# Expert stage of a hybrid encoder layer: tokens as the stationary operand, only real rows moved

## The chip, the core and the metric

The kernel runs on one core of a Trainium2 chip. The metric is the device time of one execution in microseconds (us). The engines are TensorE (PE in the profile; its weight loads, PEld, are shown apart), VectorE (DVE), ScalarE (ACT), GpSimd (POOL) and SyncE (SP, which only issues transfers). They run their own instruction streams and meet at semaphores.

## The reference, cut to what matters

One encoder layer over 768 tokens of 1024 features in fp32: norm, one input projection, a recurrent branch and latent attention, output projection, then a mixture of experts and a final norm. The expert part is what changes:

```python
# per token: the best of 4 groups, then the best 2 of its 8 experts (32 experts in all)
for e in range(N_EXPERTS):                      # 32
    h = silu(t @ w_gate[e]) * (t @ w_up[e])     # 1024 -> 256, twice
    out = out + gates[:, e:e+1] * (h @ w_down[e])   # 256 -> 1024
```

A gate is zero for all but two experts of a token, so there are 1536 (token, expert) rows. By the reference's router on its own inputs an expert gets 15 to 138 of them, 48 on average; expert 24 gets 100 and expert 25 gets 138, all others fewer.

## The kernel before

The work up to the router: the columns of `w_in` come in tiles of 128 (`load_w`, line 351, on the SP queue; each waits until the tile two before it has been split). POOL splits a tile into two parts (`split`, lines 496 and 498), and PE multiplies the tokens by it (line 648), in chunks of 256 and 512 tokens. Between these products stand the gate products of the recurrent branch (lines 611 and 614), whose scans run on DVE (lines 1376 to 1391) behind square roots on ACT (line 993). Between the sixth and the seventh `w_in` tile SP issues one more transfer: it writes zeros over the last 17 blocks of `expert_rows` in DRAM (line 378), 6800 KB, once POOL has set a tile of zeros (line 509). Those are read, times a gate, only where a block was not computed; ACT waits for it later (`ys_init`).

The expert stage: DVE ranks the rows of each expert, cuts them into blocks of `WB = 100` places (one per expert, more where an expert has more rows), and PE turns one-hot matrices into `idx`, the token of each place (line 817). An expert's second block comes after the 32 first ones, so with 138 rows as the maximum there are 33 blocks. `each_block` runs a step per block, six to a round, as each of the six weight slots (gate, up and down weights, 1 MB each) has its own place. The order on PE in a block is written out:

1. Gate and up products (line 854): 32 matmuls. A 128x128 piece of the weights is the stationary operand, the 100 tokens stream past it, and the result has the 256 hidden units across partitions.
2. `turn_rows` (line 831): 8 transposes of the next block's token rows, which POOL gathered from `xn_rows` (line 570, one block ahead); DVE copies them to `xT` (line 1567), of which there are two.
3. The down product (line 867): the hidden rows (`hT`, 128x100) are stationary, and the down weights stream in pieces of 512 columns into two of four banks.

ACT computes the tanh of silu (line 1138), DVE the two products after it (lines 1577 and 1582), ACT copies the result out (line 1143) and issues its store to `expert_rows` itself (line 1147), all 100 rows of a block. Both hidden halves `f` wait like this; PE meets the second one's `hh` only ahead of the second half of the down product. SP reloads a slot when its products are done (`load_next`, lines 451 to 454).

The end: POOL gathers each token's two rows out of `expert_rows` with 12 indirect transfers (line 585), after all stores have landed; PE adds one of them, times its gate, onto the residual row (lines 884 and 894), DVE adds the other (line 1596), then come the final norm (lines 1154 to 1606) and the store (line 475). The residual rows come into buffers of their own during the last blocks.

## Time and profile before

| | |
|---|---|
| median of 3 runs | 863.91 us (857.26 to 866.99) |
| span of the profiled execution | 860.8 us |
| mean granted TensorE clock | 0.958 of full |
| PE busy | 789.8 us (92%) |
| PE weight loads busy | 620.9 us (72%) |
| DVE, ACT, POOL busy | 393.6, 273.6, 166.6 us |
| moved by DMA | 180.69 MB |

The profile is of one execution; what it took outside its span is not given apart, and its span lies 3.1 us under the median of the runs. Busy PE counts overlapped instructions once, so it says when PE had work, not how fast it went; an instruction's own mean duration is longer than the step from one to the next.

### The profile page before, as it was taken

The page shows a single profiled execution, that of the slowest core. Times are in us where ns is not written, and L with a number is a line of the kernel's source. Part 1 is how long each engine was busy: PE and PEld are TensorE (multiplying, and loading weights), DVE is VectorE, ACT ScalarE, POOL GpSimd, SP SyncE. Part 2 cuts the span into 40 slices and gives each one's busy share as a digit, 9 for nine tenths or more (in the row PEclk, how much of TensorE's full clock was granted, in tenths as well). Part 3 has the DMA queues.
Part 4 walks back from the last instruction along what each step waited for, and adds up shares of the span by engine and source line. Part 5 has one row for each costly group of instructions (what it writes and reads, how often), then busy time and mean ns, then how long its engine had stood idle before and what let it go on. Part 6 is the DMA issues. An engine that isn't in the chain of part 4 may idle for free.

```text
span 860.8 us, 12639 instructions
## 1 busy us (share of the span) xinstructions
PE 789.8 (92%) x4702; PEld 620.9 (72%) x4702; DVE 393.6 (46%) x844; ACT 273.6 (32%) x545; POOL 166.6 (19%) x141
## 2 busy tenths in 40 slices
PE   3798899999899999999549999999999999999975
PEld 2786687865477777888538888888888888888831
DVE  4651986499765765788661111111111111111116
ACT  4617477547464565212100111111111111111113
POOL 5230942037012321000021101111111111001031
PEclk9999799999896999999759999999999999999998
DMA  6765310200600002323669999999999999999547
GB/s 208 210 215 143 80 49 1 104 1 25 244 2 0 1 1 99 122 99 123 257 246 364 362 351 366 362 359 339 351 345 348 329 330 338 335 333 300 192 157 302
DMA packets 56355, 180.69 MB, mean 210 GB/s; under 512 B 9132, under 2 KB 22572, under 8 KB 47868
## 3 DMA queue, kind: packets, MB, share of 16 engines
q1 hardware_dynamic: 43246, 140.13, 46.8%
q0 software_dynamic: 7712, 20.23, 7.8%
q10 hardware_dynamic: 5358, 19.81, 6.1%
q8 instruction: 24, 0.39, 0.2%
q14 instruction: 15, 0.12, 0.0%
HBM read 150.23 MB, written 29.92 MB: 209 GB/s over the span
## 4 chain that ended last, share of the span: by engine, by line
PE 75%; DVE 11%; DMA 6%; issue 2%; POOL 2%; ACT 2%; SPq 1%; POOLq 0%; DVEq 0%; ACTq 0%
PE bank L854 28%; PE bank L867 13%; PE bank L648 8%; PE bank L803 8%; PE bank L691 4%; PE bank L710 4%; PE bank L831 3%; DMA ring<-in_w_in 3%; PE bank L700 2%; DVE ring L1442 1%; PE bank L766 1%; PE bank L611 1%; DVE ring L1418 1%; SPq L351 1%; DMA ring<-expert_rows,pos_i 1%
## 5 line engine op out<-in xcount | busy, mean ns | idle before, releaser
L854 PEld LDWEIGHTS bank<-tmp,ring 128*128 128x128 f32 x1472 | 169.9, 194 | 12.6 <-issue 12.6
L854 PE MATMUL bank<-tmp,ring 128*128 128x100 f32 x1472 | 169.7, 277 | 1.2 <-DVE tmp L1567 1.2
L1577 DVE SCALAR_TENSOR_TENSOR rope<-rope,bank 128x100 f32<-128x100 f32 x66 | 17.1, 258 | 300.1 <-ACT rope L1138 300.1
L570 POOL DMA_INDIRECT tmp<-xn_rows,idx_now x33 | 33.5, 1016 | 316.9 <-PE bank L831 316.0
L648 PE MATMUL bank<-u_high,w_high 128*128 128x256 f32 (+3 forms) x224 | 79.4, 354 | 11.8 <-POOL w_low L498 8.8
L867 PE MATMUL bank<-ring,rope 128*100 128x512 f32 x184 | 82.8, 592 | 0.0
L1138 ACT ACTIVATE rope<-bank 128x100 f32<-128x100 f32 x66 | 16.7, 253 | 200.1 <-PE bank L854 200.1
L854 PEld LDWEIGHTS bank<-tmp,mix 128*128 128x128 f32 x640 | 73.0, 192 | 5.0 <-issue 5.0
L648 PE MATMUL bank<-u_high,w_low 128*128 128x256 f32 (+3 forms) x224 | 76.4, 341 | 0.0
L1143 ACT ACTIVATE tmp<-bank 100x512 f32<-100x512 f32 x66 | 35.8, 594 | 127.8 <-PE bank L867 127.8
L648 PE MATMUL bank<-u_low,w_high 128*128 128x256 f32 (+3 forms) x224 | 76.3, 341 | 0.0
L854 PE MATMUL bank<-tmp,mix 128*128 128x100 f32 x640 | 72.8, 275 | 0.0
L648 PEld LDWEIGHTS bank<-u_high,w_high 128*128 128x128 f32 (+1 forms) x224 | 42.2, 189 | 18.8 <-issue 8.2
L867 PEld LDWEIGHTS bank<-ring,rope 128*100 128x100 f32 x184 | 28.8, 167 | 36.3 <-issue 36.3
L803 PE MATMUL bank<-ring_parts,mix_parts 128*128 128x512 f32 x180 | 50.2, 393 | 0.0
L691 PE MATMUL bank<-ring 96*128 96x512 f32 (+1 forms) x96 | 49.8, 605 | 0.3 <-ACT ring L1030 0.3
L710 PE MATMUL bank<-ring,softm 128*128 128x64 f32 x320 | 44.3, 281 | 3.1 <-DVE mix L1468 3.1
L648 PEld LDWEIGHTS bank<-u_high,w_low 128*128 128x128 f32 (+1 forms) x224 | 42.3, 189 | 5.6 <-issue 0.5
L648 PEld LDWEIGHTS bank<-u_low,w_high 128*128 128x128 f32 (+1 forms) x224 | 42.2, 189 | 5.3
L710 PEld LDWEIGHTS bank<-ring,softm 128*128 128x128 f32 x320 | 42.6, 204 | 3.8 <-issue 3.5
L498 POOL TENSOR_TENSOR w_low<-ring,w_high 128x1024 fp32r<-128x1024 f32 (+1 forms) x14 | 37.5, 2675 | 17.7 <-ACT w_high L929 16.9
L700 PEld LDWEIGHTS bank<-consts,softm 128*128 128x128 f32 x160 | 22.2, 151 | 23.8 <-issue 17.9
(257 smaller groups left out, 1186.2 us busy)
## 6 DMA issues: line engine op xcount, KB each, us to landing
ring<-in_w_up SPq DMA_DIRECT2D x23, 1024.0 KB, 32.7
ring<-in_w_down SPq DMA_DIRECT2D x23, 1024.0 KB, 33.8
ring<-in_w_gate SPq DMA_DIRECT2D x23, 1024.0 KB, 28.0
expert_rows<-tmp ACTq DMA_DIRECT2D x33, 400.0 KB
mix<-in_w_gate SPq DMA_DIRECT2D x10, 1024.0 KB, 28.6
mix<-in_w_up SPq DMA_DIRECT2D x10, 1024.0 KB, 33.6
mix<-in_w_down SPq DMA_DIRECT2D x10, 1024.0 KB, 33.4
expert_rows<-norm_row SPq DMA_DIRECT2D x1, 6800.0 KB
```

Source lines behind the costliest of these rows:

```text
L498: po.tensor_tensor(wl[:, k, :, 0:m], raw, wh[:, k, :, 0:m].bitcast(f32), ALU.subtract).then_inc(g("wlo"), 1)
L570: po.indirect_dma_start(xg[0:WB, (s + 1) % 2, :], None, xn_d, bass.IndirectOffsetOnAxis(idx_now[:, (s + 1) % RING:(s + 1) % RING + 1], 0)) ...
L648: last = pe.matmul(psum[u % ZB][0:m, 0:tn], w[:, t % W_RING, k, 0:m], x[:, k, t0:t0 + tn], start=(k == 0 and p == 0), stop=(k == DC - 1 an ...
L691: pe.matmul(psum[n % 3][:, 0:kn], qT[0:96, h, i * P:(i + 1) * P], kT[0:96, h, k0:k0 + kn], start=True, stop=True).then_inc(g("sc"), 1)
L700: last = pe.transpose(psum[3 + n % 2][:, b * P:(b + 1) * P], prob[:, n % 2, b * P:(b + 1) * P], ident)
L710: last = pe.matmul(psum[5][:, 0:VH], probT[:, n % 2, b * P:(b + 1) * P], V[:, k0 // P + b, h * VH:(h + 1) * VH], start=(b == 0), stop=(b = ...
L803: last = pe.matmul(psum[2 + 2 * half + k][:, :], x, w[:, out], start=(c == 0 and p == 0), stop=(c == LC - 1 and p == 2))
L831: last = pe.transpose(psum[2 + j][:, c * WB:(c + 1) * WB], xg[0:WB, par, (4 * j + c) * P:(4 * j + c + 1) * P], ident[0:WB, 0:WB])
L854: last = pe.matmul(psum[f][:, t * WB:(t + 1) * WB], wgu[:, t, c, f * P:(f + 1) * P], xT[:, s % 2, c, :], start=(t == 0 and c == 0), stop=( ...
L867: last = pe.matmul(psum[4 + 2 * (s % 2) + half][0:WB, :], hT[:, k, :], wdn[:, k, half * 512:(half + 1) * 512], start=(k == 0), stop=(k == ...
L1143: ins = ac.activation(ysb[0:WB, s % 2, half * 512:(half + 1) * 512], psum[4 + 2 * (s % 2) + half][0:WB, :], ACT.Copy)
L1577: v.scalar_tensor_tensor(out=act_s[:, f, :], in0=act_t[:, f, :], scalar=1.0, in1=psum[f][:, 0:WB], op0=ALU.add, op1=ALU.mult).then_inc(g(" ...
```

## The change

- Gate and up products: the tokens (`xT`, 128x128) are the stationary operand, and the gate and up weights of one hidden half stream past as one moving operand of 256 columns (plain fp32): 16 matmuls a block. The result has tokens across partitions, so the hidden rows (`h_rows`) are transposed on PE (`turn_h`, two a block) and copied to `hT` by ACT.
- `WB` is 128. An unused place has the index `SKIP`, out of bounds for the gather and for the store, which leave such rows out. `xT`, `ysb` and the down product's banks are single.
- `expert_rows` has 1536 rows, a token's two side by side. A block's rows are stored by an indirect transfer that POOL issues (`rows_out`), one block behind. The write of zeros, its tile and the wait for it are gone.
- Gathers run two blocks ahead. The copy to `xT` is shared: ACT takes the first half, DVE the second.
- At the end SP loads each token tile's rows with a plain transfer of 1 MB, after all stores; the residual rows go into weight slots, so their load waits for the last gate and up product. The gates are computed after the last block (`token_gates`).

```diff
-WB = 100
+WB = 128
...
+SKIP = 4096
...
-        ys_d = nc.dram_tensor("expert_rows", [NBC * WB, D], f32, kind="Internal").ap()
+        ys_d = nc.dram_tensor("expert_rows", [2 * TOK, D], f32, kind="Internal").ap()
...
-        fin_x = [xb[:].rearrange("p c n -> p (c n)")[:, i * D:(i + 1) * D] for i in range(3)] + \
-                [softm[:, i * D:(i + 1) * D] for i in range(2)] + [norm_row[:, 0:D]]
+        fin_x = [slot_at(2 + i // 4)[:, i % 4 * D:(i % 4 + 1) * D] for i in range(NT)]
...
-        fin_y = ring[:, 0:2 * NT * D].rearrange("p (k i n) -> p k i n", k=2, i=NT)
-        fin_junk = ring[:, 2 * SLOT:2 * SLOT + D]
+        fin_y = [slot_at((0, 0, 1, 1, 4, 4)[i])[:, i % 2 * 2 * D:(i % 2 + 1) * 2 * D].rearrange("p (k n) -> p k n", k=2)
+                 for i in range(NT)]
...
-        ysb = tmp[:, 2 * D:4 * D].rearrange("p (b n) -> p b n", b=2)
-        xT = tmp[:, 4 * D:4 * D + 2 * DC * WB].rearrange("p (b c n) -> p b c n", b=2, c=DC)
...
+        ysb = tmp[:, 2 * D:3 * D]
+        xT = tmp[:, 4 * D:5 * D].rearrange("p (c n) -> p c n", c=DC)
+        act_t = rope[:, 1, 0:FC * P].rearrange("p (f n) -> p f n", f=FC)
+        act_s = rope[:, 1, FC * P:2 * FC * P].rearrange("p (f n) -> p f n", f=FC)
+        h_rows = norm_row[:, 0:FC * P].rearrange("p (f n) -> p f n", f=FC)
+        hT = norm_row[:, FC * P:2 * FC * P].rearrange("p (f n) -> p f n", f=FC)
...
-            sp.wait_ge(g("zero"), 1)
-            sp.dma_start(ys_d[NE * WB:, :].rearrange("(p r) d -> p r d", r=EXTRA),
-                         zeros[0:WB, :].unsqueeze(1).to_broadcast([WB, EXTRA, D])).then_inc(g("ys_init"), 16)
...
+            sp.wait_ge(g("rt_ap"), 1)
             for s in range(4, RING):
-                sp.wait_ge(g("gu"), RING + s - 4)
                 load_expert(s, s)
...
+            sp.wait_ge(g("gu"), blocks + RING)
             for i in range(NT):
-                if i % 2 == 1:
-                    sp.wait_ge(g("gu"), blocks + (i + 1) // 2)
                 sp.dma_start(fin_x[i], x2v[i]).then_inc(g("fx0"), 16)
+            sp.wait_ge(g("ys"), stored)
+            for i in range(NT):
+                sp.dma_start(fin_y[i], yv[i]).then_inc(s_fy[i], 16)
...
-            po.wait_ge(g("un"), NT)
-            po.memset(zeros, 0.0).then_inc(g("zero"), 1)
...
+            for k in range(2):
+                po.indirect_dma_start(xg[:, k, :], None, xn_d, bass.IndirectOffsetOnAxis(idx_now[:, k:k + 1], 0),
+                                      bounds_check=TOK - 1, oob_is_err=False).then_inc(g(f"xg{k}"), 16)
+            def rows_in_and_out(i, s):
                 b = i * RING + s
+                k = (s + 2) % RING
+                po.tensor_copy(idx_now[:, k:k + 1], idx[:, bass.ds(b + 2, 1)]).then_inc(g("ic"), 1)
+                po.wait_ge(g("xgp"), 2 * b + 2)
                 po.wait_ge(g("ic"), b + 1)
                 po.sem_inc(g("gather_go"), 1)
+                po.indirect_dma_start(xg[:, s % 2, :], None, xn_d, bass.IndirectOffsetOnAxis(idx_now[:, k:k + 1], 0),
+                                      bounds_check=TOK - 1, oob_is_err=False).then_inc(g(f"xg{s % 2}"), 16)
+                po.tensor_copy(rows_to_now[:, s:s + 1], rows_to[:, bass.ds(b, 1)]).then_inc(g("tc"), 1)
+                po.wait_ge(g("ye"), b + 1)
+                po.wait_ge(g("tc"), b + 2)
+                rows_out(s)
+            def rows_out(k):
+                po.sem_inc(g("gather_go"), 1)
+                po.indirect_dma_start(ys_d, bass.IndirectOffsetOnAxis(rows_to_now[:, k:k + 1], 0), ysb, None,
+                                      bounds_check=2 * TOK - 1, oob_is_err=False).then_inc(g("ys"), 16)
+            po.tensor_copy(rows_to_now[:, RING - 1:RING], rows_to[:, 0:1]).then_inc(g("tc"), 1)
+            po.wait_ge(g("tc"), 1)
+            rows_out(RING - 1)
+            each_block(po, rounds(po), rows_in_and_out)
             po.wait_ge(g("ctl"), 1)
+            blocks = po.value_load(ctl[0:1, C_BLOCKS:C_BLOCKS + 1], min_val=NE, max_val=NBC)
+            po.wait_ge(g("ys"), blocks * 16 + 16)
+            po.tensor_copy(rows_to_now[:, 0:1], rows_to[:, bass.ds(blocks, 1)]).then_inc(g("tc"), 1)
+            po.wait_ge(g("ye"), blocks + 1)
+            po.wait_ge(g("tc"), blocks + 2)
+            rows_out(0)
...
             def turn_rows(par, b, first=False):
                 pe.wait_ge(g(f"xg{par}"), 16 if first else (b - par) * 8 + 16)
-                if not first:
-                    pe.wait_ge(g("xT"), b * 2)
                 for j in range(2):
                     for c in range(4):
                         last = pe.transpose(psum[2 + j][:, c * WB:(c + 1) * WB],
-                                            xg[0:WB, par, (4 * j + c) * P:(4 * j + c + 1) * P], ident[0:WB, 0:WB])
-                last.then_inc(g("xgp"), 1)
-            pe.sem_inc(g("xgp"), 1)
+                                            xg[:, par, (4 * j + c) * P:(4 * j + c + 1) * P], ident)
+                    last.then_inc(g("xgp"), 1)
+            pe.sem_inc(g("gp2"), 1)
             pe.sem_inc(g("gu"), RING)
             pe.sem_inc(g("dn"), RING + 1)
+            pe.sem_inc(g("htp"), 2)
             pe.wait_ge(g("idx"), 1)
             turn_rows(0, 0, True)
+            def turn_h(b, f):
+                pe.wait_ge(g("hh"), b * FC + f + 2)
+                pe.transpose(psum[6 + f][:, 0:WB], h_rows[:, f, :], ident).then_inc(g("htp"), 1)
             def block_products(i, s):
                 b = i * RING + s
-                w = slot_at(s)
-                wgu = w[:, 0:2 * DC * F].rearrange("p (t c n) -> p t c n", t=2, c=DC)
-                wdn = w[:, 2 * DC * F:].rearrange("p (k n) -> p k n", k=FC)
+                wdn = slot_at(s)[:, 2 * DC * F:].rearrange("p (k n) -> p k n", k=FC)
+                wgu = slot_at(s)[:, 0:2 * DC * F].rearrange("p (t c f n) -> p f c t n", t=2, c=DC, f=FC)
                 pe.wait_ge(s_wg[s], i * 32 + 32)
-                pe.wait_ge(g("xT"), b * 2 + 2)
+                pe.wait_ge(g("xTh"), b + 1)
                 for f in range(FC):
-                    pe.wait_ge(g("hh"), b * FC + f + 1)
-                    for t in range(2):
-                        for c in range(DC):
-                            last = pe.matmul(psum[f][:, t * WB:(t + 1) * WB], wgu[:, t, c, f * P:(f + 1) * P],
-                                             xT[:, s % 2, c, :], start=(t == 0 and c == 0), stop=(t == 1 and c == DC - 1),
-                                             skip_group_check=True)
-                    if f == 0:
-                        last.then_inc(g("gp2"), 1)
-                last.then_inc(g("gu"), 1)
+                    for c in range(DC):
+                        if f == 0 and c == 4:
+                            pe.wait_ge(g("xT"), b + 1)
+                        last = pe.matmul(psum[f][:, 0:2 * P].rearrange("p (t n) -> p t n", t=2), xT[:, c, :], wgu[:, f, c],
+                                         start=(c == 0), stop=(c == DC - 1))
+                    last.then_inc(g(("gp2", "gu")[f]), 1)
+                turn_h(b, 0)
                 turn_rows((s + 1) % 2, b + 1)
+                turn_h(b, 1)
                 pe.wait_ge(s_wd[s], i * 16 + 16)
                 pe.wait_ge(g("ye"), b + 1)
                 for k in range(FC):
-                    pe.wait_ge(g("hh"), (b + 1) * FC + k + 1)
+                    pe.wait_ge(g("hte"), b * FC + k + 3)
                     for half in range(2):
-                        last = pe.matmul(psum[4 + 2 * (s % 2) + half][0:WB, :], hT[:, k, :],
-                                         wdn[:, k, half * 512:(half + 1) * 512], start=(k == 0), stop=(k == FC - 1),
-                                         skip_group_check=True)
+                        last = pe.matmul(psum[4 + half][:, :], hT[:, k, :], wdn[:, k, half * 512:(half + 1) * 512],
+                                         start=(k == 0), stop=(k == FC - 1), skip_group_check=True)
                 last.then_inc(g("dn"), 1)
...
-                if u == U_Z + 2 * (QC + KVC):
-                    ac.wait_ge(g("ys_init"), 16)
...
+            def rows_moved(b):
+                ac.wait_ge(g("xgp"), 2 * b + 1)
+                ac.activation(xT[:, 0:4, :], psum[2][:, :].rearrange("p (c n) -> p c n", c=4), ACT.Copy).then_inc(g("xTh"), 1)
+            def gate_tanh(f):
+                ac.activation(act_t[:, f, :], psum[f][:, 0:P], ACT.Tanh, scale=0.5).then_inc(g("tnh"), 1)
+            def h_out(f):
+                ac.activation(hT[:, f, :], psum[6 + f][:, 0:WB], ACT.Copy).then_inc(g("hte"), 1)
+            def block_out():
+                for half in range(2):
+                    ins = ac.activation(ysb[:, half * 512:(half + 1) * 512], psum[4 + half][:, :], ACT.Copy)
+                ins.then_inc(g("ye"), 1)
+            ac.wait_ge(g("xnst0"), 8 * NT)
+            ac.wait_ge(g("xnst1"), 8 * NT)
+            def block_moves(i, s):
+                b = i * RING + s
+                ac.wait_ge(g("gu"), b + RING)
+                gate_tanh(1)
+                ac.wait_ge(g("htp"), 2 * b + 1)
+                h_out(0)
+                rows_moved(b)
+                ac.wait_ge(g("htp"), 2 * b + 2)
+                h_out(1)
+                ac.wait_ge(g("dn"), b + RING + 1)
+                ac.wait_ge(g("ys"), b * 16 + 16)
+                block_out()
+                ac.wait_ge(g("gp2"), b + 2)
+                gate_tanh(0)
+            each_block(ac, rounds(ac), block_moves)
+            ac.wait_ge(g("ctl"), 1)
+            blocks = ac.value_load(ctl[0:1, C_BLOCKS:C_BLOCKS + 1], min_val=NE, max_val=NBC)
+            ac.wait_ge(g("gu"), blocks + RING)
+            gate_tanh(1)
+            for f in range(FC):
+                ac.wait_ge(g("htp"), blocks * FC + f + 1)
+                h_out(f)
+            ac.wait_ge(g("dn"), blocks + RING + 1)
+            ac.wait_ge(g("ys"), blocks * 16 + 16)
+            block_out()
...
-            v.tensor_copy(idx[:], psum[3][0:WB, 0:NBC]).then_inc(g("idx"), 1)
+            v.memset(rows_to[:, 0:1], SKIP)
+            v.tensor_scalar(rows_to[:, 1:NBC + 1], psum[3][0:WB, 0:NBC], float(SKIP), None, ALU.add).then_inc(g("to"), 1)
+            v.wait_ge(g("to"), 1)
+            v.tensor_scalar(idx[:], rows_to[:, 1:NBC + 1], 1, None, ALU.logical_shift_right).then_inc(g("idx"), 1)
...
+            def rows_moved(b):
+                v.wait_ge(g("xgp"), 2 * b + 2)
+                v.tensor_copy(xT[:, 4:8, :], psum[3][:, :].rearrange("p (c n) -> p c n", c=4)).then_inc(g("xT"), 1)
+            def silu(n, f):
+                v.wait_ge(g("tnh"), n)
+                v.scalar_tensor_tensor(out=act_s[:, f, :], in0=act_t[:, f, :], scalar=1.0, in1=psum[f][:, 0:P],
+                                       op0=ALU.add, op1=ALU.mult).then_inc(g("acs"), 1)
+                v.wait_ge(g("acs"), n)
+                v.tensor_tensor(h_rows[:, f, :], act_s[:, f, :], psum[f][:, P:2 * P], ALU.mult).then_inc(g("hh"), 1)
+            def block_vector(i, s):
+                silu(2 * b + 1, 1)
+                rows_moved(b)
+                silu(2 * b + 2, 0)
+            each_block(v, rounds(v), block_vector)
+            v.wait_ge(g("ctl"), 1)
+            blocks = v.value_load(ctl[0:1, C_BLOCKS:C_BLOCKS + 1], min_val=NE, max_val=NBC)
+            silu(2 * blocks + 1, 1)
+            token_gates(v, link)
```

## Rows read from the trace of the kernel before

**Rows 1.** The page: the chain that ended last, by line

```profile
PE bank L854 28%; PE bank L867 13%; PE bank L648 8%; PE bank L803 8%; PE bank L691 4%; PE bank L710 4%; PE bank L831 3%; DMA ring<-in_w_in 3%; PE bank L700 2%; DVE ring L1442 1%; PE bank L766 1%; PE bank L611 1%; DVE ring L1418 1%; SPq L351 1%; DMA ring<-expert_rows,pos_i 1%
```

**Rows 2.** Chain in time, blocks of the stage: start, length, what

```profile
449.24 9.42 PE bank L854 x64
...
462.78 7.12 PE bank L854 x64
...
474.03 7.12 PE bank L854 x64
...
819.20 3.45 PE bank L867 x8
```

**Rows 3.** Busy time by stretch in the stage: clock, DMA share, GB/s last

```profile
450.00:600.00 150.00, 150.00 (x1061) 122.99 (x1060) 25.97 (x78) 20.66 (x52) 15.89 (x27) 0.99 1.02 360
```

**Rows 4.** Chain in time, early: the wait for a weight tile

```profile
54.22 9.15 SPq L351
63.41 23.77 DMA ring<-in_w_in
87.21 2.63 POOL w_low L498
89.98 5.38 PE bank L648 x24
...
160.66 2.89 PE bank L648 x24
```

**Rows 5.** Transfers and POOL, early, in order of time

```profile
36.08 3.20 SPq L378 DMA_DIRECT2D expert_rows<-norm_row  x1
...
85.79 1.04 POOL L496 CAST w_high<-ring 128x1024 fp32r<-128x1024 f32 x1 [31.58 <-DMA ring<-in_w_in]
```

**Rows 6.** Busy time by stretch around that wait, columns as in 3

```profile
80.00:84.00 4.00, 2.66 (x12) 1.88 (x10) 1.34 (x3) 1.27 (x2) 0.00 (x0) 1.00 0.60 158
84.00:88.00 4.00, 0.00 (x0) 0.00 (x0) 1.61 (x2) 3.03 (x4) 2.13 (x2) 0.61 0.12 36
88.00:92.00 4.00, 2.02 (x9) 2.05 (x10) 3.96 (x2) 0.00 (x0) 3.86 (x3) 0.50 0.15 27
```

**Rows 7.** ACT behind that wait, in order of time

```profile
84.19 1.28 ACT L993 ACT_TABLE_LOAD   x1
```

**Rows 8.** Chain in time: fp32 matmuls ahead of line 648; transposes of 128

```profile
95.36 1.72 PE bank L611 x4
97.94 5.45 PE bank L648 x24
...
347.28 1.07 PE bank L756 x8
```

**Rows 9.** One block in order of time, from its last gate and up product

```profile
548.46 0.85 PE L831 MATMUL bank<-consts,tmp 100*128 100x100 f32 x8
548.66 0.25 ACT L1138 ACTIVATE rope<-bank 128x100 f32<-128x100 f32 x1 [3.32 <-PE bank L854]
549.15 3.60 PE L867 MATMUL bank<-ring,rope 128*100 128x512 f32 x8
549.24 0.26 DVE L1582 TENSOR_TENSOR rope<-rope,bank 128x100 f32<-128x100 f32 x1
552.78 1.08 ACT L1143 ACTIVATE tmp<-bank 100x512 f32<-100x512 f32 x2 [3.87 <-PE bank L867]
```

**Rows 10.** The gathers of the stage: from issue to landing

```profile
DMA to landing us min/median/max: 5.3/10.9/12.3
```

**Rows 11.** Chain in time, the end of the kernel

```profile
840.97 8.54 DMA ring<-expert_rows,pos_i
849.56 3.64 PE bank L894 x4
```

**Rows 12.** DMA issues: KB of one, median us to landing

```profile
ring<-in_w_in SPq DMA_DIRECT2D x13, 512.0 KB, 4.3
...
ring<-in_w_out SPq DMA_DIRECT2D x1, 4096.0 KB, 12.8
```

More of the change, by code:

```diff
@@ L108, in encoder_layer @@
         norm_row = sb("norm_row", [P, D])
+        with ExitStack() as late:
+            tmp_parts = late.enter_context(nc.sbuf_tensor("tmp_parts", [P, 6144], f32r))
         tmp = sb("tmp", [P, 6144])
@@ L219, in encoder_layer @@
-        xe = flat[:, 1600:1600 + EXTRA * NE].rearrange("p (x e) -> p x e", e=NE)
+        flat = xs[:, 0:LC * XPAD]
+        at, r, q, place, ovs, sel, blk = (flat[:, 12 * k:12 * (k + 1)] for k in range(7))
+        ovf, off, off_end = (flat[:, 96 + NE * k:96 + NE * (k + 1)] for k in range(3))
+        xe = flat[:, 192:192 + EXTRA * NE].rearrange("p (x e) -> p x e", e=NE)
+        late_at = LC * XPAD - 2048
+        E = flat[:, late_at:late_at + 2 * NT * NE].rearrange("p (i k e) -> p i k e", i=NT, k=2)
@@ L220, in encoder_layer @@
+        g4 = flat[:, late_at + 1280:late_at + 1284]
+        gat = flat[:, late_at + 1308:late_at + 1309]
+        g4b = gsm[:, 56:80].rearrange("p (i n) -> p i n", i=NT)
+        gtop, e0top, e1top, ediff, egap, gsum, den = (gsm[:, 8 * k:8 * k + NT] for k in range(7))
         q9 = softm[:, 1520:1520 + 2 * MAXQ].rearrange("p (k m) -> p k m", m=MAXQ)
@@ L270, in encoder_layer @@
         s_wg = [sem(f"s_wgu{s}") for s in range(RING)]
-        s_fy = [sem(f"s_fy{k}") for k in range(2 * NT)]
+        s_fy = [sem(f"s_fy{k}") for k in range(NT)]
         s_wd = [sem(f"s_wd{s}") for s in range(RING)]
```

160 lines of the change are left out of this document (48 added, 112 removed).

## The prediction

> **What bounds the kernel now.** I read first the chain that ended last: nearly all of its large lines are PE's, and the expert stage holds 28% (gate and up, line 854), 13% (down, 867) and 3% (transposes, 831) of the span [rows 1]. The same chain in order of time shows the stage's beat. A block is gate and up for 7.12 us, then transposes, then the down product for 3.45 us, and the next block starts 474.03 - 462.78 = 11.25 us after the last, with no wait of PE between [rows 2]. 33 of those, and 2.3 us for the slow first one (9.42 in place of 7.12), make the 373.4 us from 449.24 to the end of the last down product at 819.20 + 3.45 = 822.65. So PE's own work is the bound of the stage. The stretches show what stands close behind it: from 450 to 600 us the DMA engines are busy at 1.02 and move 360 GB/s beside a PE at 0.99 of its clock [rows 3]. PE never waits for weights there, so bytes saved in the stage are worth nothing by themselves; each PE step added or removed counts 33 times.
>
> There is a second place, which the words of the change don't name. Early on the chain leaves PE: 9.15 us on SP's queue and 23.77 us for a `w_in` tile, then POOL's split, then PE at 89.98 [rows 4]. Ahead of that tile on the queue is the write of zeros to `expert_rows` [rows 5], 6800 KB; other `w_in` tiles land in 4.3 us [rows 12]. POOL stood still for 31.58 us until this one came [rows 5].
>
> **Part 1: the zeros go.** The next `w_in` loads then follow directly. If it is asked for no earlier than 54.22, where the chain has SP's queue [rows 4], it is there by 59 and split by 63, long before PE runs dry near 82.7 (2.66 us of work behind 80) [rows 6]. What is gained is what PE lost: it is idle for 4.00 - 2.66, then 4.00, then 4.00 - 2.02, together 7.3 us, and comes back at a granted clock of 0.50 to 0.61 [rows 6], that is largely the 1.2 GHz level; its first 24 matmuls take 5.38 us where a unit of the same size at 2.4 GHz takes 2.89 [rows 4], 2.5 us more. Sum 9.8 us. What is late next? The square roots on ACT, from which DVE's scans of the first branch start, began at 84.19 [rows 7], without waiting for the tile, so this DVE work doesn't move and has to fit beside a PE that is 10 us earlier. The next product that needs it is a gate product about 25 us of PE work further on (units of 2.9 and 5.4 us, and two gate products). DVE, at 3.96 of 4.00 us from 88 to 92 [rows 6], works there beside a POOL (3.86) that splits the late tiles all at once; spread out, they leave each other more room. So I take the whole 9.8; at worst the start at half clock comes back through another wait (7.3), and the case that all of it is lost is a rival.
>
> **Part 2: gate and up.** Before, 64 records on PE (an fp32 matmul shows as two) take 7.12 us, 0.111 each. For 100 columns, streaming alone would be less: the transposes of 100 columns step by (549.15 - 548.46) / 8 = 0.086 us [rows 9]. So the weight load of 128 columns sets 0.111, and the stream hides behind it. After, 16 matmuls are 32 records of 256 columns. The row nearest to this: between the end of line 611's four records, 95.36 + 1.72 = 97.08, and line 648 at 97.94 stand four fp32 records of 256 columns on a 128x128 stationary operand (line 614), 0.215 each [rows 8]. 32 x 0.215 = 6.9 us, 0.2 less than now. Half the weight loads and 2.56 times the columns per load leave nearly the same time.
>
> The Trainium skill, "TensorE: Matmul & The Clock Gate", section "LDWEIGHTS (loading the stationary operand)", gives a load as its columns over 1.2 GHz, an estimate of 0.107 us for 128. The trace agrees with its 0.111 per record, and the sum by the page, 64 x 0.107 = 6.8 against 6.9, would make this part no gain at all.
>
> **Part 3: more transposes, and wider.** The eight of a block go from 100 to 128 columns, and two for the hidden rows are new. By the step above, 0.086 x 1.28 = 0.110 us each; the other bound is 1.07 / 8 = 0.134 [rows 8], where other edges are mixed in. I take 0.110, since the row it comes from is in the stage: 10 x 0.110 = 1.10 against 0.69. The down product keeps its eight records of 512 columns, 3.44. PE's work in a block: 6.88 + 1.10 + 3.44 = 11.42, or +0.17.
>
> **Part 4: a wait on the path.** The second hidden transpose, `turn_h(b, 1)`, needs silu of the half just computed. PE has ahead of it only the first hidden transpose and `turn_rows`: 0.99 us. The trace has the same tanh and two DVE products: PE passes on at 548.46, tanh starts at 548.66, the second product ends at 549.24 + 0.26 = 549.50 [rows 9], 1.04 us later; with 128 in place of 100 columns I add 0.03 for each of the three, 1.12. Before, the down product's first half covered this too; now it stands behind the wait. An exposed semaphore and weight load cost some 0.15 (a load step is 0.11). So 1.12 + 0.15 - 0.99 = 0.28 us of stall, between 0 (if the two just meet) and 0.4. Queued behind it are the whole down product and the next block; nobody else suffers. The copies of `hT` and `xT` on ACT are hidden: the first half is out before the down product starts, the second under its first 1.7 us. Block: 11.42 + 0.28 = 11.70, or +0.45, times 33 = +14.9 us. With both high bounds 11.42 + 0.24 + 0.40 = 12.06, +26.7; with no stall +5.6.
>
> **Part 5: rows out and in.** There are still 33 blocks (138 rows is over 128 as over 100). The bytes in the stage fall: 1536 rows each way in place of 3300, 14 MB less in all. Worth nothing while PE is the bound. POOL now issues two indirect transfers per block in place of one; it was busy for 15.89 of 150 us with its one [rows 3], so a second is hidden. The store's completion is a new loop, a rival below.
>
> **Part 6: start of the stage.** The one-hot matmuls load 128 columns in place of 100, and two small operations more stand before `idx`; against that the two halves of the copy to `xT`, now on ACT and DVE, run side by side. Each is a matter of a few operations of 0.25 to 0.6 us (the sizes in [rows 9]): I take 0, within 0.7.
>
> **Part 7: the end.** Before, the last gather lands at 840.97 + 8.54 = 849.51 [rows 11], 26.9 us after the last down product. After: copy out 1.1 [rows 9], the indirect store of the 10 rows of the last block 5.3, the least that an indirect transfer took [rows 10] (up to the median, 10.9), SP 0.4, then 6 MB of plain loads. From 512 KB in 4.3 us and 4096 KB in 12.8 [rows 12], 6144 KB take 4.3 + 5632/3584 x 8.5 = 17.7. Sum 24.5, 2.4 less. The residual rows, 3 MB, start with the last gate and up product and are in about 5.8 us after the last down product, under the store. The final norm is the same; PE's last four records took 3.64 [rows 11] for work worth 1.72, so up to 1.9 more comes back if its clock stays up. I take -2.4, between -4.3 and +3.2. The gates, now after the last block, are small operations under its down product.
>
> **Sum.** -9.8 + 14.9 + 0 - 2.4 = +2.7 us. The profiled span of 860.8 becomes 863.5; the median of the runs is 3.1 above that span, and this offset is kept: 863.9 + 2.7 = 866.6, so 867 us.
>
> **Rivals.** (A) The silu chain is covered and there is no stall: 9.3 us less than forecast, 857.3. For it: the margin is tenths of a microsecond. Against: the trace's 1.04 us is already more than 0.99.
>
> (B) The loop through the single `ysb`: copy out (1.1), POOL's wait (0.1), store until landed (X), next copy out. It decides as soon as X exceeds 11.70 - 1.2 = 10.5 us. The stage's gathers took 5.3 to 12.3, median 10.9 [rows 10]. At 10.9 the block would be 12.1 us, and after the 4.8 us that ACT has in hand (it may copy that late and still serve the tanh) (6.9 of gate and up, less 1.1 and silu's 1.0) this costs 33 x 0.4 - 4.8 = 8.4 us, 875; at 12.3 for the whole stage it is 33 x 1.8 - 4.8 = 54.6, 921. For it: the DMA engines were at 1.02 [rows 3], and weights still come first. Against: the old gathers moved 100 rows each, a store now moves 46 on average; and the demand per block is 3.5 MB in 11.7 us, 300 GB/s, where 360 were moved, so the backlog should drain within the first half of the stage. The Trainium skill, "DMA: Bandwidth & Descriptors", section "Why a DMA increments its semaphore by 16 and not by 1", says that a tile of 100 partitions is spread over 10 engines and one of 128 over 16; by that rule the store lands sooner still. No row here shows the count of engines.
>
> (C) The early gain doesn't show, since DVE or POOL is late in PE's place: +9.8, 876.4. For it: DVE has no air from 88 to 92 [rows 6]. Against: its scans didn't wait for the tile.
>
> **How the numbers follow.** Forecast (stall about 0.3, early gain kept) 0.52; A 0.20; B 0.12; C 0.09; something else, as a copy or clock effect on either side, 0.07. One per cent is about what a measurement of this kernel can tell from no change: 855.3 to 872.5. Slower than that are B, C, the upper end of the forecast (about 0.07 of its 0.52) and most of the rest: 0.33. Faster is the lower part of A with the good ends of the tail, and a little of the rest: 0.11. The remainder is 0.56. The range of 8 in 10 runs from just below A to beyond C and the near end of B, 856 to 879; the likeliest case alone is 861 to 873.
>
> **What would show it.** Early: POOL doesn't wait 31.58 us and PE is without the gap; everything from line 1014 on about 10 us earlier. Stage: gate and up at 6.9, block at 11.7, a PE wait for DVE ahead of the second hidden transpose. B would show as ACT's copy out waiting for the DMA of `expert_rows`. End: last down product to the last load about 24.5. I would be wrong if fp32 streaming of a strided pair of 128 columns steps by other than 0.215, or if skipped rows still cost time in the queue.

## The result and the profile after

| | before | after |
|---|---|---|
| median, measured side by side | 860.83 us (854.52 to 870.04, 20 runs) | 867.69 us (862.77 to 874.98, 20 runs) |
| span of the profiled execution | 860.8 us | 872.8 us |
| mean granted TensorE clock | 0.958 | 0.954 |
| PE busy | 789.8 us | 810.9 us |
| moved by DMA | 180.69 MB | 158.87 MB |

The ratio is 1.0078, 95% interval [1.0047, 1.0108]: some 0.8% slower. The ratios in this document leave out executions that took over 1.5% more than the fastest of the same kernel (one of 1190.16 us in experiment 8 is the extreme). I cut both profiled executions at the same events (the first DVE reciprocal behind the projection, the first output projection product, the first gate and up product, the end of the last down product):

| stretch, us | before | after | difference | forecast |
|---|---|---|---|---|
| projection and first scans | 166.8 | 157.2 | -9.6 | -9.8 |
| to the attention | 55.9 | 56.0 | +0.1 | 0 |
| attention | 110.6 | 117.5 | +6.9 | 0 |
| output projection, router, start | 115.9 | 115.4 | -0.5 | 0 |
| expert blocks | 373.2 | 387.5 | +14.3 | +14.9 |
| end | 38.4 | 39.2 | +0.8 | -2.4 |

The end of the last down product is taken here, and for the stretches of all experiments, as the start of its last record plus one step of 0.43 us; the chain puts it some 0.2 us later. The profiled execution of the changed kernel was one of its slowest (874.78 us, with a median of 867.69), so the 12.0 us between the two spans are more than the change is worth; experiment 10 looks at the stretch that holds the excess, the attention.

The chain of the changed kernel in order of time (start, length, what) shows the new block, to be held against [rows 2], and its last down product:

```profile
459.26 6.91 PE bank L867 x32
466.17 0.11 PE bank L854
466.28 0.87 PE bank L840 x8
467.15 0.03 issue
467.18 0.33 PE bank L854
467.51 3.44 PE bank L879 x8
470.95 6.91 PE bank L867 x32
...
830.38 3.46 PE bank L879 x8
```

Gate and up now take 6.91 us (line 867), and 470.95 - 459.26 = 11.69 us is the period. The stall is not a line of the chain; it is in the 0.33 of the second hidden transpose and the issue ahead of it. The block in order of time, against [rows 9], shows who makes it (in brackets: idle before, and who ended it):

```profile
548.04 1.04 PE L840 MATMUL bank<-consts,tmp 128*128 128x128 f32 x8
548.13 0.28 ACT L1136 ACTIVATE rope<-bank 128x128 f32<-128x128 f32 x1 [3.17 <-PE bank L867]
...
548.76 0.29 DVE L1603 TENSOR_TENSOR norm_row<-rope,bank 128x128 f32<-128x128 f32 x1
...
549.10 0.14 PEld L854 LDWEIGHTS bank<-consts,norm_row 128*128 128x128 f32 x1 [0.27 <-DVE norm_row L1603]
```

The weight load of PE's second hidden transpose begins at 549.10, 0.05 us after DVE's second product ends (548.76 + 0.29). Between gate and down stand 0.11 + 0.87 + 0.03 + 0.33 = 1.34 us, of which ten transposes are 10 x 0.109 = 1.09; the other 0.25 is the stall. The view of the waits gives it 33 times, 8.8 / 33 = 0.27 us each, and two late copies out of ACT (us waited in all, times, longest):

```profile
PEld bank L854 <- DVE norm_row L1603: 8.8, 33, 0.3
...
ACT tmp L1143 <- DMA expert_rows<-tmp,rows_to_now: 6.9, 2, 3.8
```

The second line is all that there is of rival B: two waits, not 33.

Early, the chain no longer leaves PE, where it went through SP's queue and a tile's landing in [rows 4]:

```profile
66.47 5.48 PE bank L659 x24
...
74.53 11.21 PE bank L659 x72
```

Busy time by stretch, as in [rows 3] and [rows 6]. From 84 to 88, where PE had no work before, it is full at a granted clock of 1.00; in the stage the transfers have come down from 1.02 to 0.87 and PE has gained nothing from it:

```profile
84.00:88.00 4.00, 4.00 (x24) 2.96 (x22) 1.40 (x2) 3.51 (x5) 2.09 (x2) 1.00 0.51 131
...
450.00:600.00 150.00, 149.64 (x642) 110.46 (x641) 23.94 (x65) 36.94 (x93) 31.99 (x52) 1.00 0.87 336
```

The end, by the chain, against [rows 11]:

```profile
835.03 5.19 issue
840.22 9.16 PE bank L895 x16
```

and by the transfers issued, the stores of the stage first (their number, and the median us to landing; the slowest took 8.8), against [rows 10]:

```profile
expert_rows<-tmp,rows_to_now POOLq DMA_INDIRECT x35, 5.9
```

Two lines of the program tell the two loads apart, the residual rows (471) and the expert rows (475), issues with first and last start:

```profile
L471 SPq DMA_DIRECT2D ring<-x_rows x6: 336/428/449, 829.1 to 831.4; - x6
DMA to landing us min/median/max: 3.2/6.4/8.7
...
L475 SPq DMA_DIRECT2D ring<-expert_rows x4: 320/433/761, 840.2 to 841.5; - x4
L475 SPq DMA_DIRECT2D mix<-expert_rows x2: 445/465/485, 842.3 to 842.8; - x2
DMA to landing us min/median/max: 4.9/10.1/16.1
```

The last residual rows are there at about 831.4 + 8.7 = 840.1, where PE starts on them at 840.22 (line 895). The last expert rows land at about 842.8 + 16.1 = 858.9, 25 us after the last down product's end at 833.84. But PE doesn't wait for them: it goes through from 840.22 to 863.27, and the chain leaves it for DVE at 859.85. It starts with 16 records on the residual rows in 9.16 us, 0.57 each, where the later ones take 0.43. PE had stood idle for 6.4 us before them, and the granted clock was 0.56 at their start (1.00 from 845 on):

```profile
840.00:845.00 5.00, 4.78 (x7) 2.11 (x8) 0.00 (x0) 0.00 (x0) 0.00 (x0) 0.56 0.73 265
...
860.00:865.00 5.00, 3.27 (x8) 1.14 (x6) 4.93 (x8) 2.35 (x4) 0.00 (x0) 1.00 0.52 210
```

The second line is what follows: DVE, full, adds token tile by token tile to the end.

### The profile page after: what moved, and what is told of

Same layout as the page of the kernel before. It is cut to its first block, busy times and chain, and to the rows that moved or that the text cites. A ratio compares the mean times of both kernels' runs of the same rounds, so it can differ in the third digit from the quotient of the medians.

```text
span 872.8 us, 10850 instructions
## 1 busy us (share of the span) xinstructions
PE 810.9 (93%) x3712; PEld 609.0 (70%) x3712; DVE 382.6 (44%) x808; ACT 316.4 (36%) x653; POOL 195.4 (22%) x199
## 2 busy tenths in 40 slices
DMA packets 54247, 158.87 MB, mean 182 GB/s; under 512 B 13120, under 2 KB 26560, under 8 KB 44992
## 4 chain that ended last, share of the span: by engine, by line
PE 82%; DVE 11%; issue 3%; ACT 2%; DMA 2%; POOL 0%; SPq 0%; DVEq 0%; POOLq 0%; ACTq 0%
PE bank L867 26%; PE bank L879 13%; PE bank L659 11%; PE bank L814 8%; PE bank L702 5%; PE bank L721 4%; PE bank L840 4%; PE bank L711 2%; PE bank L854 2%; PE bank L622 2%; PE bank L895 1%; DVE ring L1471 1%; PE bank L777 1%; DVE ring L1447 1%; DMA consts<-in_consts 1%
## 5 line engine op out<-in xcount | busy, mean ns | idle before, releaser
L867 PE MATMUL bank<-ring,tmp 128*128 128x256 f32 x736 | 163.9, 381 | 0.0
L867 PEld LDWEIGHTS bank<-ring,tmp 128*128 128x128 f32 x736 | 140.6, 191 | 28.9 <-issue 10.5
L879 PE MATMUL bank<-ring,norm_row 128*128 128x512 f32 x184 | 83.3, 596 | 0.0
L1143 ACT ACTIVATE tmp<-bank 128x512 f32<-128x512 f32 x68 | 36.9, 594 | 111.1 <-PE bank L879 104.2
L867 PE MATMUL bank<-mix,tmp 128*128 128x256 f32 x320 | 70.7, 379 | 0.0
L867 PEld LDWEIGHTS bank<-mix,tmp 128*128 128x128 f32 x320 | 60.8, 190 | 12.5 <-issue 4.8
L586 POOL DMA_INDIRECT expert_rows<-tmp,rows_to_now x35 | 35.7, 1021 | 133.9 <-ACT tmp L1143 133.0
L721 PE MATMUL bank<-ring,xs 128*128 128x64 f32 x320 | 47.0, 292 | 3.1 <-DVE mix L1497 3.1
L659 PEld LDWEIGHTS bank<-u_high,w_high 128*128 128x128 f32 (+1 forms) x224 | 41.8, 187 | 11.1 <-DVE u_low L1340 3.6
L721 PEld LDWEIGHTS bank<-ring,xs 128*128 128x128 f32 x320 | 45.5, 216 | 3.7 <-issue 3.5
L840 PE MATMUL bank<-consts,tmp 128*128 128x128 f32 x272 | 36.2, 277 | 6.6 <-DMA tmp<-xn_rows,idx_now 6.6
```

The costliest lines, as they stand in the source:

```text
L586: po.indirect_dma_start(ys_d, bass.IndirectOffsetOnAxis(rows_to_now[:, k:k + 1], 0), ysb, None, bounds_check=2 * TOK - 1, oob_is_err=False ...
L659: last = pe.matmul(psum[u % ZB][0:m, 0:tn], w[:, t % W_RING, k, 0:m], x[:, k, t0:t0 + tn], start=(k == 0 and p == 0), stop=(k == DC - 1 an ...
L721: last = pe.matmul(psum[5][:, 0:VH], probT[:, n % 2, b * P:(b + 1) * P], V[:, k0 // P + b, h * VH:(h + 1) * VH], start=(b == 0), stop=(b = ...
L840: last = pe.transpose(psum[2 + j][:, c * WB:(c + 1) * WB], xg[:, par, (4 * j + c) * P:(4 * j + c + 1) * P], ident)
L867: last = pe.matmul(psum[f][:, 0:2 * P].rearrange("p (t n) -> p t n", t=2), xT[:, c, :], wgu[:, f, c], start=(c == 0), stop=(c == DC - 1))
L879: last = pe.matmul(psum[4 + half][:, :], hT[:, k, :], wdn[:, k, half * 512:(half + 1) * 512], start=(k == 0), stop=(k == FC - 1), skip_gro ...
```

## The experiments

Ratios are to the kernel before on the same chip, unless said otherwise.

**1. The write of zeros put back into the changed kernel**, from 100 partitions, at its old place on the queue, into rows of its own, with POOL's memset ahead of it and ACT's wait for it; nothing reads the rows. The issue on SP:

```diff
+            sp.wait_ge(g("zero"), 1)
+            sp.dma_start(pad_d.rearrange("(p r) d -> p r d", r=17),
+                         zeros[0:100, :].unsqueeze(1).to_broadcast([100, 17, D])).then_inc(g("ys_init"), 16)
```

> The changed kernel, with the write of zeros (6800 KB, to a DRAM tensor of its own), the memset ahead of it and ACT's wait for it put back where they were. Theory: the 9.6 us by which the changed kernel is ahead when the early part ends come from this write alone; they go, PE is idle again for about 7 us before the seventh weight tile and restarts at half clock, and the time is 867.7 + 9.7 = 877.4 us, ratio to the kernel before about 1.019. Rival: the gain has another cause (other buffers, POOL's earlier splits); then the time stays at 868, ratio 1.008.

Measured: 871.10 us, ratio 1.0139 [1.0082, 1.0195]. The first stretch grew from 157.2 to 165.0 us, 7.8 of the 9.6 us that the change had won there, and the wait is back where it was:

```profile
54.24 8.44 SPq L358
...
62.73 23.48 DMA ring<-in_w_in
...
88.41 4.88 PE bank L666 x24
```

The write is what held the tile; PE's slow start costs 2.0 (4.88 against 2.89 in [rows 4]), 0.5 less than before. The time itself lies between the two that were expected (ratios 1.019 and 1.008), and its interval reaches from one to the other, so it is the trace that decides.

**2. The kernel before with the same write moved** to the start of the attention, where no weight tile is due behind it. The tile of zeros, its memset and the wait for the write (now DVE's) move with it.

```diff
-            sp.wait_ge(g("zero"), 1)
-            sp.dma_start(ys_d[NE * WB:, :].rearrange("(p r) d -> p r d", r=EXTRA),
-                         zeros[0:WB, :].unsqueeze(1).to_broadcast([WB, EXTRA, D])).then_inc(g("ys_init"), 16)
...
             load_res(0)
             load_res(1)
+            sp.wait_ge(g("zero"), 1)
+            sp.dma_start(ys_d[NE * WB:, :].rearrange("(p r) d -> p r d", r=EXTRA),
+                         zeros[0:WB, :].unsqueeze(1).to_broadcast([WB, EXTRA, D])).then_inc(g("ys_init"), 16)
```

> The kernel before, with the write of zeros moved from the middle of the w_in tiles to the start of attention, where the DMA engines move 1 GB/s; nothing else is changed. Theory: the write costs only because a w_in tile queues behind it, so the kernel before gains 9.6 us without any part of the change: 851.2 us, ratio 0.989. Rival: the gain needs the write to be gone, or something else is late next in the kernel before; then 856 to 861 us, ratio 0.995 to 1.

Measured: 855.66 us, ratio 0.9931 [0.9885, 0.9977]; first stretch 157.2, expert blocks 373.8. The whole early gain is there without the rest of the change and with all bytes still written. So the early 9.6 us belong to what stands ahead of the tile on the queue, not to the expert stage. By the medians the kernel gained 4.9 us, less than the 9.6 expected; the low end of the interval, 9.9 us, still holds it, and the rival's 0.995 lies in it too. The stretch in the profile tells the two apart, the time doesn't.

**3. `WB = 128` alone in the kernel before.**

```diff
-WB = 100
+WB = 128
```

> The kernel before with blocks of 128 places in place of 100 (weights still stationary, still 33 blocks, all 128 rows stored by ACT). Theory: the weight load of 128 columns sets the step of a gate and up record at 0.111 us, and 128 columns of stream fit under it, so gate and up stay at 7.12; only the eight transposes grow, by 0.19 us, and the block goes from 11.25 to 11.44: 6.3 us more over 33 blocks, ratio 1.007. Rival 1: stream and load add up, the record's step goes with the columns (0.111 x 1.28), and the block is 13.4: 70 us more, ratio 1.08. Rival 2: the 28% more rows gathered and stored in each block, with DMA at 1.02 before, put a wait for transfers into the stage: more than 10 us, ratio above 1.012.

Measured: 859.46 us, ratio 0.9983 [0.9944, 1.0021], where 1.007 was expected. The block came out as expected:

```profile
477.67 7.14 PE bank L854 x64
484.82 0.87 PE bank L831 x8
485.69 3.44 PE bank L867 x8
```

Gate and up stay at 7.14 for 128 columns against 7.12 for 100, so the stream doesn't set the step between 100 and 128 columns. A fixed cost of a record is out as well, for the transposes of 100 columns step by 0.086 [rows 9]. That leaves the weight load, as part 2 of the prediction had it. The stage grew by 7.1 us (380.3). The end took 35.7 us in this profile in place of 38.4, with the same code; PE's last four records took 1.98 us there in place of the 3.64 of [rows 11]. What I had missed stands in the first stretch: 157.4 us, 9.4 less than before, with the zeros still written at the old place. That write had changed too, for it runs over `WB` partitions. Busy time by stretch during it, this kernel and then the kernel before:

```profile
44.00:64.00 20.00, 20.00 (x102) 17.04 (x101) 12.43 (x8) 2.40 (x4) 7.66 (x4) 1.00 1.02 418
```

```profile
44.00:64.00 20.00, 20.00 (x101) 16.88 (x100) 12.43 (x8) 2.68 (x5) 7.66 (x4) 1.00 0.63 214
```

From 100 partitions the write kept 0.63 of the DMA engines busy, from 128 all of them, at twice the rate. The next experiment was made for this.

**4. The kernel before with the write from 128 partitions**, nothing else changed (`expert_rows` grows by 92 rows to hold it).

```diff
-            sp.dma_start(ys_d[NE * WB:, :].rearrange("(p r) d -> p r d", r=EXTRA),
-                         zeros[0:WB, :].unsqueeze(1).to_broadcast([WB, EXTRA, D])).then_inc(g("ys_init"), 16)
+            sp.dma_start(ys_d[NE * WB:, :].rearrange("(p r) d -> p r d", r=14),
+                         zeros.unsqueeze(1).to_broadcast([P, 14, D])).then_inc(g("ys_init"), 16)
```

> The kernel before with the write of zeros at its old place on the queue, but issued from 128 partitions, 14 rows each (7168 KB), in place of 100 partitions, 17 rows each (6800 KB). Both kernels are otherwise the same. Theory P (it was the partition count that made the write slow and held up the tile behind it: in the kernel before the DMA engines moved some 210 GB/s at a share of 0.63 during it, in the kernel with 128-row blocks some 415 GB/s at 1.02): the write's rate doubles, the w_in tile is there by about 68 us, POOL's wait falls from 31.58 to about 12 us, PE has no gap of 7.3 us near 80 to 90, the end of the projection comes at about 157.5 in place of 166.8 us, so -9.4 us, about 851.5 us, ratio 0.989; by the run with 128-row blocks the gain shows at 855 at worst. Theory Q (the gain in the run with 128-row blocks came from elsewhere, such as the other order of the blocks' buffers): the tile stays at 87 us, the projection ends at 166, ratio 1.000.

Measured: 848.78 us, ratio 0.9897 [0.9856, 0.9937]; first stretch 157.1 us. Theory P holds. The same stretch of time, POOL's split ahead of which it had stood still for 31.58 us in [rows 5], and the landing of all `w_in` tiles (line 351), in this kernel and then in the kernel before:

```profile
44.00:64.00 20.00, 20.00 (x100) 16.94 (x99) 12.43 (x8) 2.58 (x5) 7.76 (x5) 1.00 1.03 397
```

```profile
63.90 1.04 POOL L496 CAST w_high<-ring 128x1024 fp32r<-128x1024 f32 x1 [9.59 <-PE bank L648]
...
DMA to landing us min/median/max: 2.6/4.6/15.3
```

```profile
DMA to landing us min/median/max: 2.6/4.2/37.3
```

The slowest tile is in both the one asked for right behind the write: issued at 48.5 it landed after 15.3 us, at 63.8, and before, issued at 48.4, after 37.3. So POOL still waited for this transfer, though the view names PE (the split starts at 63.90, as the tile lands); it waited 9.59 us in place of 31.58, and PE had enough work to cover that. The write itself landed 25.3 us after its issue; for the kernel before the view gives no landing. The Trainium skill, "DMA: Bandwidth & Descriptors", section "Why a DMA increments its semaphore by 16 and not by 1", spreads 100 partitions over 10 engines and 128 over 16; the traces agree, with 0.63 (10/16 is 0.625) and 1.03.

**5. The second hidden transpose behind the first piece of the down product** in the changed kernel, so that 0.43 x 2 us of PE work cover silu (the first piece is two records).

```diff
-                turn_h(b, 1)
...
                     for half in range(2):
+                        if k == 0 and half == 1:
+                            turn_h(b, 1)
```

> The changed kernel, with the second hidden transpose moved behind the first of the four pieces of the down product (the pieces for k = 0, then 1). Theory: between the gate products and the down product lie 1.34 us, of which 1.10 are ten transposes of 0.11 and 0.24 are a wait for silu; with 0.86 us of the down product ahead of the transpose, and 0.86 behind it for the copy to hT, the wait is covered, a block takes 11.45 in place of 11.69, and 33 of them save 7.9 us: 859.8, ratio 0.999. Rival: the 1.34 us are ten transposes of 0.134 each (as the eight of 1.07 us at line 756) and hide no wait; then nothing changes, 868 us and 1.008, or it is a little slower for the copy to hT.

Measured: 861.71 us, ratio 1.0007 [0.9965, 1.0050]; stage 378.7, 8.8 us less than after. Chain:

```profile
470.39 6.91 PE bank L867 x32
...
478.27 0.86 PE bank L880 x2
479.14 0.11 PE bank L854
...
481.82 6.91 PE bank L867 x32
```

The transpose takes 0.11 in place of 0.33, the period is 481.82 - 470.39 = 11.43. So the stall was some 0.26 us a block, 8.6 in 33 blocks. The end grew by 1.9 to 41.1: the residual rows came 8.1 us after the last down product in place of 6.3. The shorter block brings that product closer to their issue by the stall alone; most of the difference is that the loads took longer, 12.4 us from the first issue (808.99) to the landing of the last in place of 11.1, and no run says why. Here the chain itself names them, and what PE does on them:

```profile
811.37 10.05 DMA ring<-x_rows
...
821.62 9.36 PE bank L896 x16
```

**6. The changed kernel at 100 places a block** (`WB = 100`, the tiles of a block over 100 places).

```diff
-WB = 128
+WB = 100
```

> The changed kernel with blocks of 100 places (tokens stationary, 100 columns of load, still 33 blocks). Theory: gate and up are bound by their stream of 256 columns and stay at 6.91; the ten transposes shrink by 0.24 us together, but they were the cover of silu, whose length goes with the hidden columns and not with the tokens, so the wait grows by about as much (0.21): the block stays within 0.1 of 11.69 and the ratio at 1.008 (1.004 to 1.011). Rival: the transposes are on the path by themselves, and the block falls by the whole 0.24, 7.9 us in all, ratio 0.999.

Measured: 871.88 us, ratio 1.0134 [1.0080, 1.0188], with a stage of 386.9 us, 0.6 less than after. The ratio is above the 1.008 expected, but its interval (six runs) overlaps that of the changed kernel, [1.0047, 1.0108], and no stretch of the profile accounts for a difference. The PE work that was saved turned into waiting, and the chain goes through silu itself:

```profile
476.60 6.92 PE bank L867 x32
483.86 0.30 DVE rope L1600
484.18 0.30 DVE norm_row L1603
484.52 0.30 PE bank L854
...
488.27 6.92 PE bank L867 x32
```

Period 488.27 - 476.60 = 11.67. With the silu path exposed, shorter transposes are worth nothing. The rival, that they would be (0.999), is out by the interval and by the period.

**7. The residual rows loaded during the stage** into buffers that are free by then (five of six).

```diff
-        fin_x = [slot_at(2 + i // 4)[:, i % 4 * D:(i % 4 + 1) * D] for i in range(NT)]
+        fin_x = [xs[:, i * D:(i + 1) * D] for i in range(NT - 1)] + [slot_at(2)[:, 0:D]]
...
-            sp.wait_ge(g("gu"), blocks + RING)
             for i in range(NT):
+                if i == NT - 1:
+                    sp.wait_ge(g("gu"), blocks + RING)
                 sp.dma_start(fin_x[i], x2v[i]).then_inc(g("fx0"), 16)
```

> The changed kernel, with five of the six residual tiles loaded during the last blocks into a buffer that is free there (the sixth still after the last gate and up product). Theory: the tail lost what its earlier loads gained, since the residual rows land 6.4 us after the last down product, PE has cooled down by then and takes 9.2 us for sixteen residual records, so that DVE's first add starts at 851.3, 17.4 after the last down product; with the rows there early, PE goes on at once at full clock and the tail is about 4.5 us shorter: 863.2, ratio 1.0026. Rival: the tail is set by the loads of the expert rows and six rounds on DVE behind them, so the early residual gains at most 1 us: 867, ratio 1.007.

Measured: 862.09 us, ratio 1.0026 [0.9979, 1.0074]; the end takes 34.5 us in place of 39.2. PE's first pass over the residual rows is off the chain (it starts after an idle stretch of 1.26 us behind the last down product, and takes 7.13 us), and the chain goes by the store, then the load:

```profile
838.37 7.31 DMA ring<-expert_rows
...
845.73 1.98 PE bank L906 x4
```

**8. Experiments 5 and 7 together.**

> The changed kernel with both edits that worked alone: the second hidden transpose between pieces of the down product (stage 8.8 us shorter, tail 1.9 longer, since the residual rows came later relative to it) and five residual tiles loaded early (tail 4.7 shorter). Theory: with the rows there early the 1.9 go as well; the stage is 378.7 and the tail 34.5, against 387.5 and 39.2: 13.5 us less than the changed kernel, ratio 0.992. Rival: the two overlap in what they give, the tail stays near 36.4 or more, ratio 0.995.

Measured: 853.73 us, ratio 0.9923 [0.9881, 0.9965]: stage 378.8, end 34.5, as expected. The two add up.

**9. The same at 100 places a block.**

> The same two edits and blocks of 100 places. Theory: with the wait for silu covered, the smaller transposes are now worth their length: 6.91 + 10 x 0.086 + 3.44 = 11.21 us a block in place of 11.45, 7.9 us less than with 128 places; stage 370.8, tail 34.5, ratio 0.983, ahead of the kernel before in every part. Rival: something else (copies on ACT, the store of a block) shows first, and 100 places bring less than 3 us: ratio 0.989 or more.

Measured: 848.96 us, ratio 0.9860 [0.9800, 0.9921], faster than both kernels. Chain:

```profile
474.62 6.91 PE bank L868 x32
481.61 0.69 PE bank L841 x8
...
485.82 6.91 PE bank L868 x32
```

Now that silu is covered, the 0.22 us of narrower transposes (0.69 for 0.87, and 0.02 for each hidden one) come through: period 485.82 - 474.62 = 11.20, stage 371.8, 7.0 less than with 128 places. The end is 38.0 us, not the 34.5 of experiment 8: PE's first eight records on the expert rows took 6.65 us, 0.83 each, at a granted clock of 0.50 (823 to 828 us).

**10. The changed kernel twice more**, for the attention stretch.

> The changed kernel once more, unchanged. It tells how far the stretch from the end of the projection's part to the output projection (the attention), 110.6 us in the profile of before and 117.5 in that of after with the same code, varies by itself. Theory: it follows the granted clock of that stretch, so it may lie anywhere from 103 to 118 us, while the early part (157.2), the router's part (115.4) and the expert stage (387.5) come out within 0.8 us of the first profile. Rival: the change itself lengthened it (a buffer or a queue shared with the part before), and it is 117 to 118 again.

> The changed kernel a third time, unchanged, for the same question: with the theory of the clock at least one of the two repeated profiles has the attention stretch under 115 us; with the rival both are at 117 to 118.

Measured: 862.11 and 865.36 us; attention 106.1 and 109.4 us, the others 156.1 and 156.9 for the projection (157.2 in the first profile; the first is 1.1 off where at most 0.8 was expected), 115.3 and 114.6 for the router's part, 387.6 and 387.3 for the expert blocks. Busy time from 225 to 325 us, the granted clock third from the end: first profile of after, the second, and experiment 1, which has the same attention code:

```profile
225.00:325.00 100.00, 96.94 (x549) 75.03 (x548) 59.46 (x186) 56.86 (x142) 27.13 (x16) 0.86 0.00 1
```

```profile
225.00:325.00 100.00, 95.36 (x586) 74.87 (x585) 64.16 (x209) 61.57 (x152) 27.27 (x16) 0.95 0.06 22
```

```profile
225.00:325.00 100.00, 93.45 (x601) 73.13 (x601) 69.04 (x223) 65.55 (x165) 27.28 (x16) 0.98 0.08 32
```

Clock 0.86, 0.95, 0.98 go with attention stretches of 117.5, 106.1, 102.8 us. The attention of equal code thus varies by 14.7 us, and the 110.6 of before lies inside, so the 6.9 us between the two first profiles can't be put down to the change. That they are the clock's rests on these rows going together. What makes one execution get less clock than the next stays open.

## Why the prediction was right, and where it was off

The forecast was 866.6 us, +2.7 on the median that I had. The side-by-side difference is +0.78% [0.47, 1.08], or 6.7 us with an interval of 4.0 to 9.3; the profiles give 12.0, or 5.1 without the attention. The sign, the size of the two large terms and the mechanisms were right. That 866.6 came within 1.1 us of 867.69 is luck in part: the median of three that I started from, 863.9, was 3.1 above that of 20 runs, 860.8, and the sum was 4.0 low. By the profiles it is 2.4 low, and that is the end: 3.2 too low there, less 0.8 in the other parts.

- **What bounds it.** Right. Bytes in the stage fell by enough to take the DMA share from 1.02 to 0.87 with no effect on PE's period.
- **Part 1, -9.8.** Measured -9.6, and nothing was late next (rival C out). The cause as I gave it, 6800 KB ahead of the tile, was half of it: experiment 4 writes more bytes at the same place, and the first stretch is as short as without them. What counts is that they went out from 100 partitions at half the rate (214 GB/s for 397). I had the rule before me and used it only for the store.
- **Part 2, -0.2.** 6.91 for 6.88 forecast. Experiment 3 shows that the stream did not set the old step. The old step was 0.111 us, so 0.2 us a block were gained.
- **Part 3, +0.41.** Ten transposes at 0.109 each, forecast 0.110.
- **Part 4, +0.28.** Measured 0.25; experiment 5 takes it away and the stage falls by 8.8 us, against 9.3 for rival A, which is thereby out for the change as made.
- **Part 5.** Rows in and out cost nothing. Stores landed in 5.9 us at the median and 8.8 at most; rival B needed more than 10.5.
- **Part 6, 0.** -0.5.
- **Part 7, -2.4.** This step failed, with +0.8 against the profile of before. The interval that I costed, last down product to last load, came out at 25 us for 24.5. The residual rows came when I had them, 6.3 us after the last down product for 5.8. What I left out is the PE work that starts only with them: 16 records in 9.16 us, where 16 x 0.43 would be 6.9 (the granted clock was 0.56 from 840 to 845, between the 1.2 and the 2.4 GHz level), and then the rest of the products in one piece. I had counted loads, and PE was the later one. From the last load to the end of the span it is 13.9 us after, 11.3 before (860.8 - 849.51), and I had let it fall to as little as 9.4 at the low end. Experiment 7 gives 4.7 us back by loading the residual rows earlier. Experiment 9 shows that the clock alone can take most of that again: the residual rows were early, and the end still took 38.0. The clock also hides part of the miss: the end of before, with its code unchanged, took 37.7, 35.7 and 35.9 us in the profiles of experiments 2, 3 and 4 and 38.4 in the first, with PE's last four records between 1.98 and 3.64 us. The end of the changed kernel took 39.2 or 39.3 in all four profiles of it (experiments 1 and 10 with it). Against the short ones it is 3.5 us longer, so the +0.8 is the least that the change costs there. The 1.9 us that I had hoped to get back from the clock came back in the kernel before itself in experiments 3 and 4.

Of the gain that the change might have had, the stage had none to give: 0.2 us a block from gate and up against 0.40 for wider and additional transposes and 0.25 of exposed silu.

## What to carry to other kernels

Before you swap the stationary and the moving operand, look which of the two, the load or the stream, sets the step, and what the new layout costs behind it: here half as many loads with streams of 256 columns gave 6.91 for 7.12, and the layout that it left (rows that must be transposed back) cost more. When a product's result has to pass ACT and DVE before PE can go on, count the PE work that lies under that path to a tenth of a microsecond, and if it is short, put the dependent instruction one independent product further on; 0.25 us x 33 = 8.3 us was more than the 6.7 that the whole change lost. And look at the partition count of each large transfer, and at what is queued behind it: one line (128 partitions in place of 100) gave as much early as all of this change.

## What was not expected of the hardware

During a write to DRAM from 100 partitions the DMA engines were busy at 0.63 and moved 214 GB/s (44 to 64 us), during one from 128 partitions at 1.03 and 397 GB/s, and the tile queued behind it landed after 37.3 us in the one case and 15.3 in the other. The attention, a string of dependent steps with the same code, took 102.8 to 117.5 us from one execution to another, with a granted clock of 0.98 to 0.86 in it, and the end of the kernel before took 35.7 to 38.4; a difference of one profile in such a stretch says nothing of a change.
